# The retention norm and its gate inside the attention stage: tanh from PSUM and Newton steps on GpSimd

## The chip, the cores and the metric

The kernel runs on all 8 cores of one Trainium2 chip, each core with its own program execution and no exchange between them. The metric is the device time in microseconds of the slowest core. The engines are named PE (TensorE), DVE (VectorE), ACT (ScalarE), POOL (GpSimd) and SP (SyncE).

## The reference

One decoder layer on x of 1024 tokens and 1024 channels, float32. One projection of the normed stream feeds two mixers, attention with three branches (compressed, selected, window) and a chunkwise retention. The part that the change touches is the end of the retention:

```python
ret = _retention(q_r, k_r, v_r.reshape(B, S, N_HEADS_R, VAL_DIM_R))
ret = (ret - jnp.mean(ret, -1, keepdims=True)) * lax.rsqrt(jnp.var(ret, -1, keepdims=True) + EPS)
y_r = (jax.nn.silu(g_r.astype(jnp.float32)) * ret.reshape(B, S, -1)).astype(x.dtype)
m_a, m_b = jnp.split(jax.nn.sigmoid(m_logit), 2, axis=-1)
mix = (m_a * (y_a @ w_branch_a[l]) + m_b * (y_r @ w_branch_b[l])) @ w_out[l]
```

There are 4 retention heads of 256 values. The mean and the variance are taken per row and head. `g_r` is 1024 columns of the projection, `h @ w`, where h is x times a per-row factor (the reciprocal root of its mean square) and a gain. After the mixers come an output projection, a norm, and a SwiGLU feed-forward part of 2816 columns.

## The kernel before

Each core computes 128 rows of the output, its own chunk (`OWN`), and everything of the earlier rows that these need. Weights arrive in blocks of 128x2048 floats (1 MB). SP loads them in one fixed order into a ring of slots; a load into a slot waits until PE has finished with the block that was there (`multiplied`). ACT rounds each block to a high part, and DVE or POOL subtracts to get the low part; every product is three matmuls (`matmul3`, L329 to L331).

The work comes in four stages, each written out for every engine (`stage1_pe` and so on); an engine runs its own list strictly in order, and semaphores tie the lists together. Stage 3 is the attention over 16 heads in 64 steps, `STEPS`. In step s PE turns four 128x128 tiles of probabilities (`probs_pe`, L1219), computes the scores of a later head in every second step (`scores_pe`), multiplies probabilities and values in every second step (`pv_pe`), and does a few blocks of other projections as filling (`fill_pe`): first the retention gate in two tiles of 512 columns, then the merge gates in four, then branch b in two. `FILL_TO` spreads the filling over the steps. It comes to 8, 11, 12, 13, 14, 14, 15, 16, 16, 18, 19 and so on for steps 1 to 11, and `FILLED_AT`, the step in which a tile is full, begins -1, 8, 16, 25. All tiles of the filling use one PSUM bank, `F_BANK`; PE waits for `fill_out` before it starts the next tile.

The tiles turned in step s go through ACT (`probs_act`, the high part, L1291) and DVE (`probs_dve`, the low part, L1297), in two buffers: `probs_pe` of step s waits for DVE's low part of step s - 2. ACT also computes the exponentials (`exp_act`, L1306) after DVE's maximum (`max_dve`), and POOL multiplies the window and compressed probabilities by their weights (`weigh_pool`, L1420) four or more steps ahead of PE. `weigh_pool` stands in steps 3, 7, 11, ..., the copies of queries (`query_pool`, L984) in steps 1, 5, 9, .... Half splits of weights (`half_split_act` L288, `half_split_pool` L312) stand for block 20 in POOL's steps 3 and 4, for 21 in 4 and 5, for 22 in 7 and 8, for 23 in 12 and 13; on ACT they stand one step ahead. `pair_add` (L1355) is in step 11.

The retention norm lies in between. DVE takes the statistics in steps 2 to 5 and aggregates in step 6 (`norm_stats_dve`, L1082 and L1084). `NORM_AT` is 9. In step 9 ACT takes the square root (L1374) and the SiLU of the whole gate (L1376), which need other activation tables than the exponential; in step 10 DVE takes the reciprocal (L1088) and minus mean times reciprocal (L1090) in `norm_dve`; in steps 11 to 14 ACT scales and shifts one head each (`norm_act`, L1095); in step 13 POOL multiplies by the gate (`norm_pool`, L1103). ACT fetches a full filling tile out of PSUM with `fill_act` (L1327), at the head of the step after the one that filled it. ACT's list for one step is, in order: `fill_act`, `probs_act`, `exp_act`, `pair_hi_act`, root and SiLU, `norm_act`, half splits. DVE's is: `weights_dve`, `probs_dve`, `max_dve`, `pair_sum_dve`, statistics, `norm_stats_dve`, `norm_dve`.

Of the kernel before, what the change touches and what calls it, by code (L numbers as in the profile page):

```python
# [14 lines left out]
FR = mybir.dt.float32r  # L15
ALU = mybir.AluOpType
# [3 lines left out]
P = 128  # L20
# [8 lines left out]
HALF = 512  # L29
# [5 lines left out]
RH = 4  # L35
# [59 lines left out]
def layer(nc, xt_d, x_d, w_d, const_d, rope_d, pad_d, gain_d, out_d):  # L95
    with ExitStack() as ctx:
# [20 lines left out]
        aqscale = tile(ctx, "att_query_scale", [1])  # L117
# [531 lines left out]
        def stage1_sp(sp):  # L649
# [42 lines left out]
        bn, agg, ln_ve, ln_std, ln_rs, ret_ln = (  # L692
            sem("ret_bn"), sem("ret_agg"), sem("ret_var"), sem("ret_std"), sem("ret_rstd"), sem("ret_normed"))
# [212 lines left out]
        def stage2_act(act):  # L906
# [20 lines left out]
            act.wait_ge(q_scale, 1)  # L927
# [70 lines left out]
        def stage2_dve(dve):  # L998
# [15 lines left out]
            dve.wait_ge(kr_roped, CH)  # L1014
            nc.vector.tensor_scalar(qscale[:], const[:, C_DQ:C_DQ + RH], rs_own, None, ALU.mult).then_inc(q_scale, 1)
# [61 lines left out]

        def norm_stats_dve(dve):

            dve.wait_ge(bn, RH)  # L1080
            for h in range(RH):
                nc.vector.bn_aggr(mv[:, h, :], bst[:, h, :]).then_inc(agg, 1)  # L1082
            dve.wait_ge(agg, RH)
            nc.vector.tensor_scalar(lnv[:, 0, :], mv[:, :, 1], EPS, None, ALU.add).then_inc(ln_ve, 1)  # L1084

        def norm_dve(dve):
            dve.wait_ge(ln_std, 1)
            nc.vector.reciprocal(lnv[:, 2, :], lnv[:, 1, :]).then_inc(ln_rs, 1)  # L1088
            dve.wait_ge(ln_rs, 1)
            nc.vector.scalar_tensor_tensor(out=lnv[:, 0, :], in0=mv[:, :, 0], scalar=-1.0, in1=lnv[:, 2, :],  # L1090
                                           op0=ALU.mult, op1=ALU.mult).then_inc(ln_rs, 1)

        def norm_act(act, h):
            act.wait_ge(ln_rs, 2)
            nc.scalar.activation(ret[:, h, :], ret[:, h, :], ACT.Identity, bias=lnv[:, 0, h:h + 1],  # L1095
                                 scale=lnv[:, 2, h:h + 1]).then_inc(ret_ln, 1)

        def norm_pool(pool):

            pool.wait_ge(ret_ln, RH)  # L1100
            pool.wait_ge(r_silu, 1)
            flat = ret[:].rearrange("p h e -> p (h e)")
            nc.gpsimd.tensor_tensor(flat, flat, glog[:], ALU.mult).then_inc(r_y, 1)  # L1103
# [46 lines left out]
        fill_out, r_silu, r_y = sem("fill_out"), sem("ret_silu"), sem("ret_y_done")  # L1150
# [34 lines left out]
        assert max(SPLIT_AT.values()) + 1 < STEPS  # L1185
        NORM_AT, TURN_AT = FILLED_AT[1] + 1, (FILLED_AT[3] + 1, FILLED_AT[4] + 1)
# [236 lines left out]
        def stage3_pool(pool):  # L1423
# [5 lines left out]
            for s in range(STEPS):  # L1429
# [14 lines left out]
        def stage3_dve(dve):  # L1444
            for s in range(STEPS):
                if s % 2 == 1 and s >= 3 and s - 2 + 8 <= STEPS:
# [16 lines left out]
                if s == NORM_AT + 1:  # L1463
                    norm_dve(dve)
# [465 lines left out]
```

## Time and profile before

| what | us |
|---|---|
| median of 3 runs (lowest, highest) | 506.95 (505.89, 509.23) |
| profiled execution, its own time | 509.57 |
| its span, slowest core (core 1) | 507.8 |
| spans of the other cores | 499.7 to 505.5 |
| busy in the span: PE, DVE, ACT, POOL | 467.1, 351.5, 310.8, 238.8 |

The span runs from the first to the last instruction of a core; the time is a little more. Busy time of PE is the time in which a matmul was under way, so PE can be busy and slow: the granted clock, given as a share of 2.4 GHz, tells which. Positions in the timeline are microseconds from the span's start, and other cores reach the same work at positions up to some microseconds earlier.

### The profile page before, as it was taken

To read this page: it belongs to the slowest core of one execution; us is meant where nothing else is said; L and a number is where in the kernel's file an instruction comes from. 1 tells how busy PE (TensorE), PEld (TensorE's weight loads), DVE (VectorE), ACT (ScalarE), POOL (GpSimd) and SP (SyncE) were. 2 spreads that over 40 slices of the span, in tenths; PEclk is the share of its full clock that TensorE was granted. 3 is DMA by queue.
4 is the path that set the end of the run, shared out by engine and by line. 5 is a ranking of instruction groups with operands and counts; after the bars stand their busy time and mean duration, and the time that the engine had idled before them with its cause. 6 is when DMAs were issued, how large, how long until landed. Compare 5 with 4: busy or idle time off the path is not lost.

```text
span 507.8 us, 6780 instructions; the slowest of 8 cores (499.7 to 507.8 us)
## 1 busy us (share of the span) xinstructions
PE 467.1 (92%) x2461; PEld 390.5 (77%) x2461; DVE 351.5 (69%) x521; ACT 310.8 (61%) x495; POOL 238.8 (47%) x223
## 2 busy tenths in 40 slices
PE   1898999999999988999959999999899699999985
PEld 0686888888887878998848888888675588887764
DVE  2449648547328979766766687767567999878875
ACT  3456343242225664877978688787765768667772
POOL 1159736536434337867587789576961200000000
PEclk9899999999999999999997999999989899999999
DMA  7966220220034799824231323354659999999961
GB/s 188 319 216 217 83 85 4 80 83 6 36 121 143 223 310 277 252 84 165 103 146 25 143 84 132 119 183 150 201 200 321 339 310 320 347 336 343 342 254 41
DMA packets 15473, 93.08 MB, mean 183 GB/s; under 512 B 2000, under 2 KB 2128, under 8 KB 5968
## 3 DMA queue, kind: packets, MB, share of 16 engines
q1 hardware_dynamic: 14256, 88.67, 51.9%
q0 software_dynamic: 1184, 3.98, 3.1%
q8 instruction: 20, 0.33, 0.3%
q14 instruction: 13, 0.11, 0.1%
HBM read 90.25 MB, written 0.52 MB: 179 GB/s over the span
## 4 chain that ended last, share of the span: by engine, by line
PE 67%; DMA 12%; DVE 9%; ACT 5%; issue 3%; POOL 2%; SPq 2%; DVEq 0%; ACTq 0%; POOLq 0%
PE ps L329 18%; PE ps L331 17%; PE ps L330 17%; DMA w_raw_ring<-weights 8%; DMA rope_tables<-rope 4%; PE ps L1237 3%; PE ps L1219 3%; DVE w_lo_ring L325 3%; PE ps L1198 2%; PE ps L1195 2%; PE ps L744 1%; DVE probs_T_lo_even L1297 1%; DVE neg_max L1395 1%; ACT w_hi_ring L288 1%; DVE ret_ln L1090 1%
## 5 line engine op out<-in xcount | busy, mean ns | idle before, releaser
L325 DVE TENSOR_TENSOR w_lo_ring<-w_raw_ring,w_hi_ring 128x2048 fp32r<-128x2048 f32 (+1 forms) x35 | 84.2, 2419 | 18.2 <-ACT w_hi_ring L282 18.0
L282 ACT ACTIVATE w_hi_ring<-w_raw_ring 128x2048 fp32r<-128x2048 f32 (+1 forms) x38 | 70.9, 1875 | 24.3 <-DMA w_raw_ring<-weights 24.3
L312 POOL TENSOR_TENSOR w_lo_ring<-w_raw_ring,w_hi_ring 128x1024 fp32r<-128x1024 f32 x30 | 71.2, 2387 | 0.7 <-ACT w_hi_ring L288 0.5
L329 PE MATMUL ps<-w_hi_ring,x_T_hi_odd 128*128 128x512 f32 (+2 forms) x172 | 65.0, 378 | 3.6 <-DVE w_lo_ring L325 3.6
L331 PE MATMUL ps<-w_lo_ring,x_T_hi_odd 128*128 128x512 f32 (+2 forms) x172 | 63.3, 368 | 0.0
L330 PE MATMUL ps<-w_hi_ring,x_T_lo_odd 128*128 128x512 f32 (+2 forms) x172 | 63.3, 368 | 0.0
L540 DVE SCALAR_TENSOR_TENSOR ret_state_pre<-ps,const_table,ret_state_pre 128x512 f32<-128x512 f32 x48 | 33.1, 751 | 28.6 <-PE ps L331 28.6
L329 PEld LDWEIGHTS ps<-w_hi_ring,x_T_hi_odd 128*128 128x128 f32 x172 | 33.1, 192 | 9.2 <-issue 3.4
L1297 DVE TENSOR_TENSOR probs_T_lo_even<-ps,probs_T_hi_even 128x512 fp32r<-128x512 f32 x32 | 22.0, 686 | 25.1 <-ACT probs_T_hi_even L1291 25.1
L1420 POOL TENSOR_TENSOR probs_win_cmp<-probs_win_cmp,row_weight 128x640 f32<-128x640 f32 (+1 forms) x32 | 24.1, 775 | 31.6 <-DVE row_weight L1411 31.6
L329 PE MATMUL ps<-w_hi_ring,x_T_hi_even 128*128 128x512 f32 x64 | 26.1, 407 | 13.6 <-DVE w_lo_ring L555 11.3
L329 PE MATMUL ps<-w_hi_ring,rows_T_hi 128*128 128x512 f32 x88 | 37.0, 421 | 1.5 <-DVE rows_T_lo L1512 1.4
L331 PEld LDWEIGHTS ps<-w_lo_ring,x_T_hi_odd 128*128 128x128 f32 x172 | 32.7, 190 | 5.6
L330 PEld LDWEIGHTS ps<-w_hi_ring,x_T_lo_odd 128*128 128x128 f32 x172 | 33.0, 192 | 4.4
L330 PE MATMUL ps<-w_hi_ring,rows_T_lo 128*128 128x512 f32 x88 | 35.8, 407 | 0.0
L331 PE MATMUL ps<-w_lo_ring,rows_T_hi 128*128 128x512 f32 x88 | 35.6, 405 | 0.0
L288 ACT ACTIVATE w_hi_ring<-w_raw_ring 128x1024 fp32r<-128x1024 f32 x30 | 31.7, 1061 | 3.3 <-DMA w_raw_ring<-weights 3.3
L1297 DVE TENSOR_TENSOR probs_T_lo_odd<-ps,probs_T_hi_odd 128x512 fp32r<-128x512 f32 (+1 forms) x32 | 17.6, 554 | 13.6 <-ACT probs_T_hi_odd L1291 13.5
L331 PE MATMUL ps<-w_lo_ring,x_T_hi_even 128*128 128x512 f32 x64 | 26.1, 408 | 0.0
L330 PE MATMUL ps<-w_hi_ring,x_T_lo_even 128*128 128x512 f32 x64 | 25.9, 405 | 0.0
L329 PEld LDWEIGHTS ps<-w_hi_ring,x_T_hi_even 128*128 128x128 f32 x64 | 12.5, 196 | 16.5 <-issue 14.0
L325 DVE TENSOR_TENSOR w_lo_last<-w_raw_last,w_hi_last 128x2048 fp32r<-128x2048 f32 x10 | 22.8, 2287 | 3.5 <-ACT w_hi_last L282 3.3
(334 smaller groups left out, 1340.7 us busy)
## 6 DMA issues: line engine op xcount, KB each, us to landing
w_raw_ring<-weights SPq DMA_DIRECT2D x52, 1024.0 KB, 8.4
w_raw_last<-weights SPq DMA_DIRECT2D x11, 1024.0 KB, 12.6
w_raw_late<-weights SPq DMA_DIRECT2D x6, 1024.0 KB, 12.1
x_rows<-x SPq DMA_DIRECT2D x8, 512.0 KB, 4.0
x_T_raw<-x_T SPq DMA_DIRECT2D x6, 512.0 KB, 4.9
w_raw_more<-weights SPq DMA_DIRECT2D x2, 1024.0 KB, 9.9
gain_rows<-gains POOLq DMA_DIRECT2D x3, 512.0 KB, 9.7
rope_tables<-rope SPq DMA_DIRECT2D x1, 1152.0 KB, 21.8
```

The lines of the kernel that those rows point to most:

```text
L282: nc.scalar.activation(split_of(b)[0], raw_of(b), ACT.Copy).then_inc(block_hi, 1)
L288: done = nc.scalar.activation(split_of(b)[0][:, at], raw_of(b)[:, at], ACT.Copy)
L312: done = nc.gpsimd.tensor_tensor(lo[:, at], raw_of(b)[:, at], hi[:, at].bitcast(F32), ALU.subtract)
L325: nc.vector.tensor_tensor(lo, raw_of(b), hi.bitcast(F32), ALU.subtract).then_inc(block_lo, 1)
L329: nc.tensor.matmul(out, xh_, wh_, start=first, stop=False)
L330: nc.tensor.matmul(out, xl_, wh_, start=False, stop=False)
L331: return nc.tensor.matmul(out, xh_, wl_, start=False, stop=last)
L540: nc.vector.scalar_tensor_tensor(out=G[:, f, :], in0=ps[:, 5 + i % 3, :], scalar=g, in1=G[:, f, :], op0=ALU.mult, op1=ALU.add).then_inc(g_ ...
L1219: mm = nc.tensor.transpose(ps[0:w, T_BANK + s % 2, j * P:(j + 1) * P], (Ps if kind == "sel" else Pw)[:, p % 3, kb * P:kb * P + w], ident)
L1237: mm = nc.tensor.matmul(ps[:, O_BANK, at].rearrange("p (a n) -> p a n", a=2), v, part[u % 2][0:w, :, j * P:(j + 1) * P], start=g in (0, 2) ...
L1297: nc.vector.tensor_tensor(ptl[u % 2][:, s % 2, 0:w], ps[:, T_BANK + s % 2, 0:w], pth[u % 2][:, s % 2, 0:w].bitcast(F32), ALU.subtract).the ...
L1420: done = nc.gpsimd.tensor_tensor(x, x, w, ALU.mult)
```

## The change

- The gate is no longer SiLU over the whole tile. With z the raw product in PSUM and r0 the row's factor, SiLU(r0 z) is r0 z / 2 times (1 + tanh(r0 z / 2)). ACT writes tanh with scale `half_rs` (r0 / 2) out of PSUM, DVE adds 1 and multiplies by the same PSUM tile (`gate_dve`). `fill_out` now comes from DVE for the two gate tiles. The factor r0 / 2 goes into the norm's scale.
- The reciprocal root of the variance is no longer a square root on ACT and a reciprocal on DVE. DVE adds EPS and makes a first guess on the bits of the float (one more operation, in step 6), and POOL refines it in three Newton steps of four operations each, in steps 7, 8 and 9 (`newton_pool`), and folds r0 / 2 and the mean in with three more in step 10 (`fold_pool`). All of them work on 128x4.
- `norm_act`, in the same steps 11 to 14, waits for the fold.
- DVE makes `half_rs` (two one-column operations) in stage 2.

```diff
         def norm_stats_dve(dve):
...
-            nc.vector.tensor_scalar(lnv[:, 0, :], mv[:, :, 1], EPS, None, ALU.add).then_inc(ln_ve, 1)
-
-        def norm_dve(dve):
-            dve.wait_ge(ln_std, 1)
-            nc.vector.reciprocal(lnv[:, 2, :], lnv[:, 1, :]).then_inc(ln_rs, 1)
+            nc.vector.tensor_scalar(v_, mv[:, :, 1], EPS, None, ALU.add).then_inc(ln_rs, 1)
             dve.wait_ge(ln_rs, 1)
-            nc.vector.scalar_tensor_tensor(out=lnv[:, 0, :], in0=mv[:, :, 0], scalar=-1.0, in1=lnv[:, 2, :],
-                                           op0=ALU.mult, op1=ALU.mult).then_inc(ln_rs, 1)
+            nc.vector.tensor_scalar(r_.bitcast(I32), v_.bitcast(I32), -0.5, float(0x5f3759df), ALU.mult, ALU.add)\
+                .then_inc(ln_rs, 1)
+        def newton_pool(pool, i):
+            pool.wait_ge(ln_rs, 2 + 4 * i)
+            nc.gpsimd.tensor_tensor(t_, r_, r_, ALU.mult).then_inc(ln_rs, 1)
+            pool.wait_ge(ln_rs, 3 + 4 * i)
+            nc.gpsimd.tensor_tensor(t_, t_, v_, ALU.mult).then_inc(ln_rs, 1)
+            pool.wait_ge(ln_rs, 4 + 4 * i)
+            nc.gpsimd.tensor_scalar(t_, t_, -0.5, 1.5, ALU.mult, ALU.add).then_inc(ln_rs, 1)
+            pool.wait_ge(ln_rs, 5 + 4 * i)
+            nc.gpsimd.tensor_tensor(r_, r_, t_, ALU.mult).then_inc(ln_rs, 1)
+        def fold_pool(pool):
+            pool.wait_ge(ln_rs, 2 + 4 * NEWTON)
+            nc.gpsimd.tensor_tensor(v_, r_, half_rs[:, 1:2].to_broadcast([P, RH]), ALU.mult).then_inc(ln_fold, 1)
+            nc.gpsimd.tensor_tensor(r_, r_, half_rs[:, 0:1].to_broadcast([P, RH]), ALU.mult).then_inc(ln_fold, 1)
+            pool.wait_ge(ln_fold, 2)
+            nc.gpsimd.tensor_tensor(v_, v_, mv[:, :, 0], ALU.mult).then_inc(ln_fold, 1)
         def norm_act(act, h):
-            act.wait_ge(ln_rs, 2)
+            act.wait_ge(ln_fold, 3)
...
         def norm_pool(pool):
             pool.wait_ge(ret_ln, RH)
-            pool.wait_ge(r_silu, 1)
+            pool.wait_ge(fill_out, 2)
...
+            if FILLERS[j] == "gate":
+                nc.scalar.activation(glog[:, j * HALF:(j + 1) * HALF], ps[:, F_BANK, :], ACT.Tanh, scale=half_rs[:, 0:1]).then_inc(g_tanh, 1)
+                return
...
+        def gate_dve(dve, j):
+            at = slice(j * HALF, (j + 1) * HALF)
+            dve.wait_ge(g_tanh, j + 1)
+            nc.vector.scalar_tensor_tensor(out=glog[:, at], in0=glog[:, at], scalar=1.0, in1=ps[:, F_BANK, :],
+                                           op0=ALU.add, op1=ALU.mult).then_inc(fill_out, 1)
...
-                if s == NORM_AT:
-                    act.wait_ge(ln_ve, 1)
-                    nc.scalar.activation(lnv[:, 1, :], lnv[:, 0, :], ACT.Sqrt).then_inc(ln_std, 1)
-                    act.wait_ge(fill_out, 2)
-                    nc.scalar.activation(glog[:], glog[:], ACT.Silu).then_inc(r_silu, 1)
...
+                if s in range(3 + RH, 3 + RH + NEWTON):
+                    newton_pool(pool, s - 3 - RH)
+                if s == 3 + RH + NEWTON:
+                    fold_pool(pool)
...
         def stage3_dve(dve):
             for s in range(STEPS):
+                for j in range(FILLERS.count("gate")):
+                    if s - 1 == FILLED_AT[j]:
+                        gate_dve(dve, j)
...
-                if s == NORM_AT + 1:
-                    norm_dve(dve)
```

On POOL, `newton_pool` and `fold_pool` stand after the step's `query_pool`, `pair_add`, `weigh_pool` and `pair_lo`, and ahead of its half splits.

## Rows read from the trace of the kernel before

**Rows 1.** The page's first line: span and cores.

```profile
span 507.8 us, 6780 instructions; the slowest of 8 cores (499.7 to 507.8 us)
```

**Rows 2.** Busy time by stretch, core 1: length, engines (instructions), PE clock, DMA share, GB/s.

```profile
core 1: us, PE busy (x) PEld busy (x) DVE busy (x) ACT busy (x) POOL busy (x), PEclk, DMA share, GB/s
266.00:272.00 6.00, 6.00 (x25) 5.37 (x24) 3.31 (x8) 5.44 (x12) 2.93 (x3) 0.52 0.05 22
...
275.00:300.00 25.00, 24.25 (x155) 20.53 (x154) 18.27 (x49) 19.67 (x40) 21.96 (x20) 1.00 0.36 127
```

**Rows 3.** Timeline of PE, steps 12, 13, 14, 16; then core 2, steps 14, 16.

```profile
259.79 0.63 PE L1219 MATMUL ps<-const_table,probs_win_cmp 128*128 128x128 f32 x4 [1.93 <-DVE probs_T_lo_odd L1297]
...
265.70 1.09 PE L1219 MATMUL ps<-const_table,probs_win_cmp 128*128 128x128 f32 x4 [3.56 <-DVE probs_T_lo_odd L1297]
...
269.57 0.63 PE L1219 MATMUL ps<-const_table,probs_win_cmp 128*128 128x128 f32 x2
...
274.52 0.60 PE L1219 MATMUL ps<-const_table,probs_sel 128*128 128x128 f32 x4
...
265.39 0.38 PE L1219 MATMUL ps<-const_table,probs_win_cmp 128*128 128x128 f32 x2
...
269.35 0.60 PE L1219 MATMUL ps<-const_table,probs_sel 128*128 128x128 f32 x4
```

**Rows 4.** Timeline of DVE, core 1: start, length, what, wait before it.

```profile
234.96 0.69 DVE L1297 TENSOR_TENSOR probs_T_lo_even<-ps,probs_T_hi_even 128x512 fp32r<-128x512 f32 x1 [1.38 <-ACT probs_T_hi_even L1291]
...
249.12 1.42 DVE L1084 TENSOR_SCALAR ret_ln<-ret_mean_var 128x4 f32<-128x4 f32 x1
...
258.95 0.69 DVE L1297 TENSOR_TENSOR probs_T_lo_odd<-ps,probs_T_hi_odd 128x512 fp32r<-128x512 f32 x1 [3.05 <-ACT probs_T_hi_odd L1291]
...
260.62 3.94 DVE L1090 SCALAR_TENSOR_TENSOR ret_ln<-ret_mean_var,ret_ln 128x4 f32<-128x4 f32 x1
```

**Rows 5.** Timeline of ACT, core 1.

```profile
233.76 0.69 ACT L1327 ACTIVATE ret_gate<-ps,rstd 128x512 f32<-128x512 f32 x1 [0.62 <-PE ps L331]
...
254.56 1.28 ACT L1374 ACT_TABLE_LOAD   x1
...
259.42 1.28 ACT L1306 ACT_TABLE_LOAD   x1
...
264.60 0.60 ACT L1095 ACTIVATE ret_y<-ret_y,ret_ln 128x256 f32<-128x256 f32 x1 [2.70 <-DVE ret_ln L1090]
...
266.05 0.57 ACT L1291 ACTIVATE probs_T_hi_even<-ps 128x512 fp32r<-128x512 f32 x1
```

**Rows 6.** Timeline of POOL, core 1.

```profile
246.64 1.51 POOL L1420 TENSOR_TENSOR probs_win_cmp<-probs_win_cmp,row_weight 128x640 f32<-128x640 f32 x2 [8.97 <-DVE row_weight L1411]
248.11 7.10 POOL L312 TENSOR_TENSOR w_lo_ring<-w_raw_ring,w_hi_ring 128x1024 fp32r<-128x1024 f32 x3
...
257.75 1.51 POOL L1420 TENSOR_TENSOR probs_win_cmp<-probs_win_cmp,row_weight 128x640 f32<-128x640 f32 x2
259.21 4.68 POOL L312 TENSOR_TENSOR w_lo_ring<-w_raw_ring,w_hi_ring 128x1024 fp32r<-128x1024 f32 x2
263.83 0.29 POOL L984 CAST q_hi_one<-q_hi_lo 64x128 fp32r<-64x128 f32 x1
264.08 0.45 POOL L1355 TENSOR_TENSOR att_y_T<-att_y_near,att_y_far 128x128 f32<-128x128 f32 x1
```

**Rows 7.** POOL's groups by shape: busy us, mean ns, idle before.

```profile
L1420 POOL TENSOR_TENSOR probs_win_cmp<-probs_win_cmp,row_weight 128x640 f32<-128x640 f32 x16 | 20.1, 1255 | 31.6 <-DVE row_weight L1411 31.6
...
L602 POOL TENSOR_TENSOR k_rows<-k_rows,rope_tables 128x256 f32<-128x256 f32 x8 | 6.8, 846 | 0.6
...
L1420 POOL TENSOR_TENSOR probs_win_cmp<-probs_win_cmp,row_weight 128x64 f32<-128x64 f32 x16 | 4.7, 295 | 0.0
...
L1924 POOL MEMSET const-float32-0.0<- 128x1 f32 x1 | 0.1, 93 | 0.2 <-issue 0.2
```

**Rows 8.** The costliest groups of the page, DVE: weight splits and a product from PSUM.

```profile
L325 DVE TENSOR_TENSOR w_lo_ring<-w_raw_ring,w_hi_ring 128x2048 fp32r<-128x2048 f32 (+1 forms) x35 | 84.2, 2419 | 18.2 <-ACT w_hi_ring L282 18.0
...
L540 DVE SCALAR_TENSOR_TENSOR ret_state_pre<-ps,const_table,ret_state_pre 128x512 f32<-128x512 f32 x48 | 33.1, 751 | 28.6 <-PE ps L331 28.6
```

More of the change, by code:

```diff
@@ L15 @@
 FR = mybir.dt.float32r
+I32 = mybir.dt.int32
 ALU = mybir.AluOpType
@@ L116, in layer @@
         qscale = tile(ctx, "query_scale", [RH])
-        aqscale = tile(ctx, "att_query_scale", [1])
+        aqscale, half_rs = tile(ctx, "att_query_scale", [1]), tile(ctx, "half_rstd", [2])
         tot = tile(ctx, "row_stats", [16])
@@ L691, in layer @@
         in_done, im_out, o_done, o_out = sem("ret_inner_done"), sem("ret_inner_out"), sem("ret_o_done"), sem("ret_o_out")
-        bn, agg, ln_ve, ln_std, ln_rs, ret_ln = (
-            sem("ret_bn"), sem("ret_agg"), sem("ret_var"), sem("ret_std"), sem("ret_rstd"), sem("ret_normed"))
+        bn, agg, ln_rs, ln_fold, ret_ln = (
+            sem("ret_bn"), sem("ret_agg"), sem("ret_rstd_steps"), sem("ret_rstd_folded"), sem("ret_normed"))
         rs_own = rstd[:, OWN:OWN + 1]
@@ L926, in stage2_act @@
             act.wait_ge(multiplied, n_mult(B_QR + 1))
-            act.wait_ge(q_scale, 1)
+            act.wait_ge(q_scale, 3)
             for h in range(RH):
@@ L1014, in stage2_dve @@
             dve.wait_ge(kr_roped, CH)
+            for i, half in enumerate((0.5, -0.5)):
+                nc.vector.tensor_scalar(half_rs[:, i:i + 1], rs_own, half, None, ALU.mult).then_inc(q_scale, 1)
             nc.vector.tensor_scalar(qscale[:], const[:, C_DQ:C_DQ + RH], rs_own, None, ALU.mult).then_inc(q_scale, 1)
@@ L1076, in stage2_dve @@
             weights_dve(dve, 1, 1)
+        v_, t_, r_ = (lnv[:, i, :] for i in range(3))
         def norm_stats_dve(dve):
@@ L1149, in layer @@
         g_exp, g_one, g_inv, g_ok = sem("gate_exp"), sem("gate_one"), sem("gate_sigmoid"), sem("gate_valid")
-        fill_out, r_silu, r_y = sem("fill_out"), sem("ret_silu"), sem("ret_y_done")
+        fill_out, g_tanh, r_y = sem("fill_out"), sem("ret_gate_tanh"), sem("ret_y_done")
         q_zero, q_one = sem("q_zeros_set"), sem("q_ones_set")
@@ L1185, in layer @@
         assert max(SPLIT_AT.values()) + 1 < STEPS
+        NEWTON = 3
         NORM_AT, TURN_AT = FILLED_AT[1] + 1, (FILLED_AT[3] + 1, FILLED_AT[4] + 1)
@@ L1324, in fill_act @@
             else:
-                dst, scale = (glog if FILLERS[j] == "gate" else mlog)[:], rs_own
+                dst, scale = mlog[:], rs_own
             at = j - FILLERS.index(FILLERS[j])
             nc.scalar.activation(dst[:, at * HALF:(at + 1) * HALF], ps[:, F_BANK, :], ACT.Copy, scale=scale).then_inc(fill_out, 1)
+        def gate_dve(dve, j):
[3 more added lines that the diff above has]
+                                           op0=ALU.add, op1=ALU.mult).then_inc(fill_out, 1)
         def pair_hi_act(act, pair):
```

## The prediction

> **What bounds the kernel now.** I begin with the spans of the cores [rows 1]. The profiled execution has a span of 507.8 us and a time of 509.57 us, so 1.8 us lie around the span; its time is 2.6 us above the median of the runs shown, 506.95 us. I work on the profiled one and take the difference over to the median. Differences under 1% (5.07 us) count as no change, about what a measurement of this kernel can tell.
>
> The change touches the attention stage, so the table of stretches comes next [rows 2]. From 275 to 300 us TensorE (PE) is busy 24.25 of 25 us at full granted clock: there PE sets the pace, and what arrives late at the start of this stretch stays late, since its weight loads are triggered by blocks that PE has finished. In 266 to 272 us the granted clock is 0.52, so PE ran at 1.2 GHz and not 2.4.
>
> Why it does so stands in PE's timeline [rows 3]. The transposes of one step (`probs_pe`, L1219) mark where a step starts. Step 12 starts at 259.79 after 1.93 us of waiting, step 13 at 265.70 after 3.56 us; both waited for VectorE's (DVE's) low part of an earlier step (L1297). Step 14 starts at 269.57 and step 16 at 274.52.
>
> DVE's timeline [rows 4] and ScalarE's (ACT's) [rows 5] tell who held DVE. ACT runs three table loads between 254.56 and 260.70 (square root, SiLU, exponential again; the first and the last are shown), and DVE idles 3.05 us to 258.95 behind them. That is step 12's wait. Then DVE's L1090, a multiplication on 4 columns, takes 3.94 us instead of some 0.2, from 260.62 to 264.56. That is step 13's wait, and ACT's first `norm_act` waits 2.70 us for it as well, to 264.60.
>
> Last, GpSimd's (POOL's) timeline [rows 6]. From 246.64 to 264.53 POOL has no gap at all: a weighting for step 3, three halves of weight splits, a query copy and a split (not shown), the weighting of step 7 at 257.75, two halves for steps 7 and 8 at 259.21, the query copy of step 9 at 263.83, ended at 264.12, and `pair_add` of step 11. So POOL is some 8 us behind PE: it starts step 7's work at 257.75, when PE is in step 11. L1090 ended 0.03 us after this run of POOL did. This backlog decides the forecast.
>
> **The change, part by part.**
>
> *Removed from ACT:* three table loads of 1.28 us [rows 5], a square root and the SiLU. It is 3.85 us for the loads alone. PE saw 1.93 us of it as a wait.
>
> *Removed from DVE:* the reciprocal and L1090 (3.94 us). If nothing took their place, PE would save 3.56 us.
>
> *Newton steps and fold, on POOL.* They are 3 times 4 operations and 3 more, 15 in all, on 4 columns, at POOL's steps 7, 8, 9 and 10. POOL has no operation of 4 columns in the trace. From above: the smallest two-input operation has 64 columns and 295 ns [rows 7]; with 0.075 us for each wait on its own result (0.6 us for 8 waits in the row of L602) it makes 0.37 x 15 = 5.6 us. From below: a one-column fill takes 93 ns, and 15 make 1.4 us. The two shapes of L1420 give a slope of (1255 - 295) / 576 = 1.67 ns a column, and so a fixed part of 188 ns and 195 ns at 4 columns. That is the nearest price, as it is the same operation: 15 x 0.195 + 14 x 0.075 = 3.9 us.
>
> What matters is where they stand. POOL's order is fixed, and everything that came before `pair_add` still comes before the fold. Step 9's query copy ended at 264.12. With 3.9 us for the new operations the fold ends at 268.0; with 0.3 us more for the gate (below), at 268.3. ACT's `norm_act(0)`, in ACT's step 11, waits for the fold. It started at 264.60 before, and is now at 268.3, 3.7 us later: the three table loads are gone, and the wait behind them is longer. Behind this wait ACT holds a half split and its high part of step 12 [rows 5], then `norm_act(1)`, another half split and the high part of step 13; PE needs DVE's low part of step 12 for its step 14.
>
> *So PE:* it gets through steps 12 and 13 early, since their inputs come from ACT work ahead of the wait, and then waits at step 14. Step 12's high part ended at 266.62 and now ends at 270.3; DVE's low part takes 0.69 and PE begins step 14 at about 271.1, against 269.57. Steps 14 and 15 take 3.96 us at 2.4 GHz (core 2, 265.39 to 269.35, whose clock was full there [rows 3]). What PE does at 1.2 GHz after its wait comes on top. In core 1 the low stretch cost 6 x (1 - 0.52) = 2.9 us [rows 2], in core 2 nothing behind step 13. PE's new wait, from about 264.5 to 271, is longer than the old one, so I go nearer to core 1 and take 2.2. Step 16 then starts at 271.1 + 3.96 + 2.2 = 277.3, against 274.52: 2.8 us later.
>
> *Gate through tanh.* ACT's tanh of 128x512 replaces a scaled copy of the same shape (0.69 us at 233.76 [rows 5]), priced the same. DVE gets two products of 128x512 with one operand out of PSUM. The like is L540 with 751 ns [rows 8]. The first stands in DVE's step 0. There DVE idled 1.38 us until 234.96 for ACT [rows 4]; the tanh ends at about 234.45, the product at 235.25, and the low part of step 0 is 0.3 us late. This goes through the maximum and the exponential to POOL's start at 246.64, hence the 0.3 above. From below it is 0, where that chain has slack, from above the whole 0.75. The second stands in step 9 and is late inside the time in which PE will wait anyway: nothing. `half_rs` is two one-column operations in stage 2, among DVE's weight splits, in front of which DVE idles 18.2 us in all, 18.0 of them for ACT [rows 8]: nothing, at most 0.4.
>
> *The second operation on v (bits to a first guess) on DVE,* of 4 columns. Its like is L1084, which took 1.42 us while POOL ran a half split and ended with it (250.54; POOL began its split at 248.11 and takes 2.37 each [rows 4, 6]). The new one starts in the next half split and should take 2.3 us, or 4.6 if it loses one more. Steps 9 to 13 of PE are late by that. Without its two waits step 13 would start at 265.70 - 1.93 - 3.56 = 260.2 and end some 2 us later, at 262.2; with 2.3 to 4.6 on top it ends at 264.5 to 266.8, still ahead of 271.1: nothing. If the wait at step 14 did not exist, it would cost 2.3. The Trainium skill, page "SBUF — State Buffer", section "SBUF: two separate sides", says that VectorE and GpSimd hold a shared pair of ports exclusively for a whole instruction when VectorE has two SBUF inputs or a two-port mode. L1084's and L1090's durations agree.
>
> **Sum:** + 2.8 us, from 509.57 to 512.4 in the profile's terms and from 506.95 to 509.7 on the median. With its own bounds (Newton part 1.4 to 5.6 us instead of 3.9; clock 0 to 2.9 instead of 2.2; gate 0 to 0.75) the low end is 2.8 - 2.5 - 2.2 - 0.3 = -2.2 us and the high end 2.8 + 1.7 + 0.7 + 0.45 = +5.7 us, so 504.8 to 512.6 us.
>
> **The rivals.**
>
> *A: the fold is not waited for, and the stalls simply go.* PE loses 1.93 and 3.56 us of waits and the 2.9 us of the low clock, 8.4 us, and pays 0.3 and 0.75 for the gate: 7.3 us less, 499.7. For it: ACT and DVE really are freed of 3.85 and 4.1 us. Against it: POOL's gapless run to 264.53. It would need POOL to reach step 10 before about 261, with 17.5 us of unchanged work ahead of it.
>
> *B: small operations on GpSimd cost far more than the fixed part of the larger ones.* The mechanism is the same, the fold later. The limit of 5.07 us is passed when the 15 operations take 2.3 us more than my 3.9, so 0.41 us each with their waits. At 0.45 us each, what `pair_add` takes for 128 columns [rows 6], and 0.075 us of wait, they make 7.9 us: 4.0 more, and +6.8 in all, 513.8. Against it: the 64-column row at 295 ns.
>
> *C: tanh isn't in the table that is loaded for the exponential.* Then each gate tile brings two table loads, 2.57 us. In step 0 they lie in front of the high part on which DVE and PE wait and delay POOL's run as well: 2.6 us more, 512.3. In step 9 they fall in the wait. The change then doesn't do what it says. The trace of before holds no tanh and tells nothing of this. The Trainium skill, page "ScalarE: Activation LUTs", section "Table sets: the hidden batching unit", lists tanh in the exponential's set, which speaks against C; the same page prices a switch at 2.66 us with a drain, where the rows show a load of 1.28 and the next activation 0.02 us behind it.
>
> **How the numbers follow.** Forecast 0.68, A 0.08, B 0.14, C 0.05, others 0.05. The forecast's own range holds mostly within 1%, with 0.04 of it above. Faster by over 1%: A, 0.08, and 0.01 of others. Slower by over 1%: B 0.12, C 0.03, the forecast's tail 0.04, together 0.19. Within 1%: 0.72. The range goes from 504.5 to 513.5 us: it leaves out A and the far half of B.
>
> **What would show it.** In the profile after: no table load in ACT between 233 and 370 us; POOL's 15 operations of 0.2 us split by the half splits, the fold's end at 268 us; ACT's `norm_act(0)` waiting for it over 4 us; PE without a wait at step 13 but with one of about 6 us at step 14, step 16 at about 277. The forecast is wrong if the fold ends before 262, or if PE's longest wait in this part is under 2 us.

## The result and the profile after

The changed kernel takes 511.97 us (median of 6 runs, 511.32 to 514.44) against 506.95 us (505.89 to 509.24) for the kernel before: a ratio of 1.0108, 95% interval 1.0085 to 1.013, so 5.0 us slower by the medians and 5.5 by the ratio. Some executions of every kernel here have the cores of one die at a lower granted clock and take longer, and the ratios leave them out. The forecast was 509.7 us with a range of 504.5 to 513.5. The range holds the result; the size is 2.3 us short. The profiled execution took 513.05 us.

The page's first line of the changed kernel, against [rows 1]:

```profile
span 511.3 us, 6793 instructions; the slowest of 8 cores (502.2 to 511.3 us)
```

The slowest core is now core 6 and was core 1, so starts are compared as distances from the start of step 0, or as means over the 8 cores. Step 0 starts here at (before, core 1, then changed, core 6):

```profile
233.56 0.60 PE L1219 MATMUL ps<-const_table,probs_sel 128*128 128x128 f32 x4
...
232.71 0.60 PE L1240 MATMUL ps<-const_table,probs_sel 128*128 128x128 f32 x4
```

First GpSimd's timeline of the changed kernel, against [rows 6]; the columns are start, length, engine, line, operation, and in brackets the idle time before it with its releaser.

```profile
245.91 1.51 POOL L1445 TENSOR_TENSOR probs_win_cmp<-probs_win_cmp,row_weight 128x640 f32<-128x640 f32 x2 [9.04 <-DVE row_weight L1436]
...
258.44 0.19 POOL L1097 TENSOR_TENSOR ret_ln<-ret_ln 128x4 f32<-128x4 f32 x1
258.71 0.20 POOL L1099 TENSOR_TENSOR ret_ln<-ret_ln 128x4 f32<-128x4 f32 x1
259.01 0.19 POOL L1101 TENSOR_SCALAR ret_ln<-ret_ln 128x4 f32<-128x4 f32 x1
259.28 0.20 POOL L1103 TENSOR_TENSOR ret_ln<-ret_ln 128x4 f32<-128x4 f32 x1
259.43 2.39 POOL L313 TENSOR_TENSOR w_lo_ring<-w_raw_ring,w_hi_ring 128x1024 fp32r<-128x1024 f32 x1
...
266.86 0.20 POOL L1111 TENSOR_TENSOR ret_ln<-ret_ln,ret_mean_var 128x4 f32<-128x4 f32 x1
267.01 0.45 POOL L1385 TENSOR_TENSOR att_y_T<-att_y_near,att_y_far 128x128 f32<-128x128 f32 x1
```

The run starts 13.20 us after step 0 (13.08 before) and has again no idle time in it. Its new members are four operations of 0.19 to 0.20 us with starts 0.27 to 0.30 us apart, three times, each group behind a half split or a weighting. The fold ends at 267.06.

ScalarE's timeline of the changed kernel, against [rows 5]; between 230 and 290 us it has no table load.

```profile
232.90 0.69 ACT L1344 ACTIVATE ret_gate<-ps,half_rstd 128x512 f32<-128x512 f32 x1 [0.64 <-PE ps L332]
...
267.10 0.60 ACT L1115 ACTIVATE ret_y<-ret_y,ret_ln 128x256 f32<-128x256 f32 x1 [6.61 <-POOL ret_ln L1111]
268.55 0.57 ACT L1312 ACTIVATE probs_T_hi_even<-ps 128x512 fp32r<-128x512 f32 x1
```

The first `norm_act` starts 0.04 us behind the fold, after a wait of 6.61 us. VectorE's timeline of the changed kernel, against [rows 4]:

```profile
233.62 0.69 DVE L1356 SCALAR_TENSOR_TENSOR ret_gate<-ret_gate,ps 128x512 f32<-128x512 f32 x1 [0.91 <-ACT ret_gate L1344]
234.23 0.68 DVE L1318 TENSOR_TENSOR probs_T_lo_even<-ps,probs_T_hi_even 128x512 fp32r<-128x512 f32 x1
...
248.38 1.41 DVE L1089 TENSOR_SCALAR ret_ln<-ret_mean_var 128x4 f32<-128x4 f32 x1
249.83 2.29 DVE L1091 TENSOR_SCALAR ret_ln<-ret_ln 128x4 int32<-128x4 int32 x1
...
269.15 0.69 DVE L1318 TENSOR_TENSOR probs_T_lo_even<-ps,probs_T_hi_even 128x512 fp32r<-128x512 f32 x1 [8.90 <-ACT probs_T_hi_even L1312]
```

The tanh and the product stand where the forecast put them, and the first guess (L1091) takes the 2.29 us of a half split's rest. Step 12's low part comes at 269.15, behind ScalarE. TensorE's timeline of the changed kernel, steps 9, 12, 13, 14 and 16, against [rows 3]:

```profile
252.91 0.63 PE L1240 MATMUL ps<-const_table,probs_sel 128*128 128x128 f32 x4 [1.97 <-DVE probs_T_lo_odd L1318]
...
259.48 0.60 PE L1240 MATMUL ps<-const_table,probs_win_cmp 128*128 128x128 f32 x4
261.65 0.60 PE L1240 MATMUL ps<-const_table,probs_win_cmp 128*128 128x128 f32 x4
269.99 0.66 PE L1240 MATMUL ps<-const_table,probs_win_cmp 128*128 128x128 f32 x2 [6.10 <-DVE probs_T_lo_even L1318]
...
276.83 0.60 PE L1240 MATMUL ps<-const_table,probs_sel 128*128 128x128 f32 x4
```

The waits at steps 12 and 13 are gone and one of 6.10 us stands at step 14. What it does to the granted clock stands in the stretches of core 6, against [rows 2] (columns as there):

```profile
264.00:270.00 6.00, 0.01 (x1) 0.04 (x1) 0.85 (x2) 2.90 (x5) 3.06 (x10) 0.67 0.32 137
270.00:277.00 7.00, 7.00 (x28) 6.16 (x29) 4.03 (x12) 6.30 (x16) 5.43 (x5) 0.55 0.02 5
277.00:284.00 7.00, 7.00 (x46) 6.01 (x45) 5.75 (x14) 5.01 (x9) 7.00 (x6) 1.00 0.34 123
```

TensorE stands idle for 6 us, then works at 1.2 GHz for nearly all of the next 7 (0.55), and from 277 on at 2.4 GHz. From step 14 to 16 it takes 6.84 us here.

**A first look at where the time is.** I took from every core's timeline the end of stage 1 (the start of the last L540 of before, L541 after), and the starts of steps 0, 16 and 63. Means over 8 cores, in us, each from one profiled execution; the experiments stand in it already:

| kernel | stage 1 ends | to step 0 | steps 0 to 16 | steps 16 to 63 | from 63 to the end |
|---|---|---|---|---|---|
| before | 158.5 | 73.9 | 39.7 | 94.3 | 136.4 |
| before, second profile (e8) | 158.5 | 74.1 | 40.1 | 93.9 | 136.1 |
| after | 159.6 | 73.3 | 43.4 | 94.2 | 135.9 |
| e1 norm 6 steps later | 160.0 | 73.8 | 36.2 | 95.9 | 135.5 |
| e2 no Newton steps | 159.7 | 73.8 | 39.2 | 95.1 | 136.0 |
| e3 six Newton steps | 160.5 | 73.9 | 46.8 | 93.9 | 136.1 |
| e4 first guess on GpSimd | 160.3 | 73.4 | 44.0 | 93.9 | 136.2 |
| e5 late norm, chain in one slot | 161.0 | 74.0 | 33.0 | 96.5 | 137.0 |
| e6 gate alone | 160.4 | 73.9 | 40.2 | 94.4 | 136.9 |
| e7 Newton alone | 160.8 | 73.8 | 43.3 | 94.1 | 136.7 |
| e9 before + 2 floats | 159.5 | 73.4 | 38.9 | 94.7 | 135.8 |
| e12 before + 15 floats | 160.2 | 73.5 | 39.7 | 94.8 | 135.5 |
| e10 after, no new tile | 157.7 | 73.3 | 43.4 | 93.9 | 135.5 |
| e11 e5, no new tile | 157.6 | 73.2 | 33.0 | 96.4 | 135.7 |

Against before, the changed kernel loses 3.7 us in steps 0 to 16, where the forecast looked, and 1.1 us in stage 1, in which the change touches no instruction. The table's total is 3.5 us longer, as the two profiled times are (513.05 and 509.57); the medians differ by 5.0. Rows of different chips compare only roughly: the medians of the kernel before on the chips of the experiments are 506.91, 508.66 and 505.98 us. So two things were to be settled: is it the chain on GpSimd that sets steps 0 to 16, and what slows stage 1?

### The profile page after: what moved, and what is told of

Read it like the earlier page. It is cut to its first block, busy times and chain, and to the rows that moved or that the text cites. A ratio compares the mean times of both kernels' runs of the same rounds, so it can differ in the third digit from the quotient of the medians.

```text
span 511.3 us, 6793 instructions; the slowest of 8 cores (502.2 to 511.3 us)
## 1 busy us (share of the span) xinstructions
PE 469.5 (92%) x2461; PEld 390.1 (76%) x2461; DVE 350.1 (68%) x524; ACT 305.6 (60%) x490; POOL 243.6 (48%) x238
## 4 chain that ended last, share of the span: by engine, by line
PE 61%; DMA 14%; DVE 7%; POOL 7%; ACT 6%; issue 3%; SPq 1%; DVEq 0%; ACTq 0%; POOLq 0%
PE ps L330 16%; PE ps L332 16%; PE ps L331 16%; DMA w_raw_ring<-weights 6%; DMA rope_tables<-rope 4%; DMA gain_rows<-gains 3%; POOL w_lo_ring L313 3%; PE ps L1258 3%; PE ps L1240 2%; PE ps L1219 2%; PE ps L745 1%; PE ps L1216 1%; ACT w_hi_ring L289 1%; DVE probs_T_lo_even L1318 1%; DVE w_lo_ring L326 1%
## 5 line engine op out<-in xcount | busy, mean ns | idle before, releaser
L326 DVE TENSOR_TENSOR w_lo_ring<-w_raw_ring,w_hi_ring 128x2048 fp32r<-128x2048 f32 (+1 forms) x35 | 82.3, 2366 | 16.4 <-ACT w_hi_ring L283 16.2
L541 DVE SCALAR_TENSOR_TENSOR ret_state_pre<-ps,const_table,ret_state_pre 128x512 f32<-128x512 f32 x48 | 33.1, 750 | 33.3 <-PE ps L332 33.3
L1240 PE MATMUL ps<-const_table,probs_win_cmp 128*128 128x128 f32 x96 | 16.3, 280 | 8.9 <-DVE probs_T_lo_even L1318 8.9
```

The lines of the kernel that those rows point to most:

```text
L326: nc.vector.tensor_tensor(lo, raw_of(b), hi.bitcast(F32), ALU.subtract).then_inc(block_lo, 1)
L541: nc.vector.scalar_tensor_tensor(out=G[:, f, :], in0=ps[:, 5 + i % 3, :], scalar=g, in1=G[:, f, :], op0=ALU.mult, op1=ALU.add).then_inc(g_ ...
L1240: mm = nc.tensor.transpose(ps[0:w, T_BANK + s % 2, j * P:(j + 1) * P], (Ps if kind == "sel" else Pw)[:, p % 3, kb * P:kb * P + w], ident)
```

## The experiments

Ratios are to the kernel before, run on the same chip as the experiment; e1 to e4 shared one chip, e5 to e8 one, and e9 to e12 one.

**e1: nobody waits for the fold in time.** The norm's four activations move from ScalarE's steps 11 to 14 to 17 to 20, and the gate's product behind them.

```diff
-                if s in range(NORM_AT + 2, NORM_AT + 2 + RH):
-                    norm_act(act, s - NORM_AT - 2)
+                if s in range(NORM_AT + 8, NORM_AT + 8 + RH):
+                    norm_act(act, s - NORM_AT - 8)
...
-                if s == NORM_AT + RH:
+                if s == NORM_AT + 8 + RH:
```

> Theory (the fold's wait sets the end): with norm_act in steps 17 to 20 the fold (POOL, some 34.4 us behind step 0) is done when ACT asks for it (step 17 starts over 35 us behind step 0 and norm_act comes later still). PE's 6.1 us wait at step 14 goes, and with it most of the 1.2 GHz stretch in steps 14 and 15; the 2.0 us wait at step 9 behind DVE's operation on the bits stays. Steps 0 to 16 take 36 to 37 us (43.4 changed, 39.6 before, means over the cores), so about 3 us less than before: 503 to 505 us. Rival (POOL's backlog or the clock loses the time wherever the norm stands): the wait moves to steps 17 to 20, and the time stays at 510 to 513 us.

Measured: 1.0012 (0.9993 to 1.0031). Steps 0 to 16 take 36.2 us, 7.2 less than in the changed kernel, so the wait for the fold did hold TensorE. But not all of it comes back. A new wait stands in the table of waits, 252 to 285 us, of e1 (columns: engine, tile, line, releaser: us in total, times, longest):

```profile
PEld ps L1240 <- issue: 4.1, 4, 2.4
DVE probs_T_lo_odd L1318 <- ACT probs_T_hi_odd L1312: 3.1, 1, 3.1
...
ACT rows_T_hi L1361 <- POOL att_y_T L1385: 2.1, 1, 2.1
```

ScalarE waits 2.1 us for `pair_add`, which stands behind the Newton steps in GpSimd's order: the next consumer of the same late engine. No run shows how much of the rest is due to this wait. Steps 16 to 63 are 1.6 us longer than before, and stage 1 1.5 us. At 507.36 us the time is 2.4 us above the end of what I expected.

**e2 and e3: no Newton step, and twice as many.** e2 leaves out the twelve operations (its deviation is the bare first guess); e3 makes two steps in each place.

```diff
-            pool.wait_ge(ln_rs, 2 + 4 * NEWTON)
+            pool.wait_ge(ln_rs, 2)
...
-                if s in range(3 + RH, 3 + RH + NEWTON):
-                    newton_pool(pool, s - 3 - RH)
```

```diff
-                    newton_pool(pool, s - 3 - RH)
+                    newton_pool(pool, 2 * (s - 3 - RH))
+                    newton_pool(pool, 2 * (s - 3 - RH) + 1)
```

> Leaves out the three Newton steps; the first guess is folded in as it is. Theory (the 12 operations on POOL count one for one, through the fold): they take 12 x 0.28 = 3.4 us, the fold ends 3.4 us earlier and the kernel is 3 to 3.5 us faster than the changed one: 508.5 to 509 us. Rival (the half splits in front of the fold, or DVE, would hold ACT anyway): less than 1.5 us faster, above 510.5 us.

> Six Newton steps instead of three, two in each of POOL's steps 7, 8 and 9. Theory: 3.4 us more for the fold and 3 to 3.5 us more for the kernel, 515 to 515.5 us. Rival (GpSimd's small operations are hidden, and the 5 us come from the gate on DVE or from the clock): 511.5 to 512.5 us.

Measured: 1.0057 (1.0039 to 1.0075) and 1.0196 (1.0175 to 1.0217), that is 509.14 and 516.18 us (medians) on a chip where before takes 506.91. Steps 0 to 16 take 39.2, 43.4 and 46.8 us with 0, 12 and 24 operations: 4.2 and 3.4 us for twelve of them, where GpSimd's timeline makes one 0.20 us and the step from one to the next 0.28. The longest wait of ScalarE goes the same way, in the tables of waits, 252 to 285 us, of e2:

```profile
ACT ret_y L1115 <- POOL ret_ln L1111: 3.2, 1, 3.2
```

of the changed kernel:

```profile
ACT ret_y L1115 <- POOL ret_ln L1111: 6.6, 1, 6.6
PE ps L1240 <- DVE probs_T_lo_even L1318: 6.1, 1, 6.1
```

and of e3:

```profile
ACT ret_y L1115 <- POOL ret_ln L1111: 9.6, 1, 9.6
PE ps L1240 <- DVE probs_T_lo_even L1318: 8.3, 1, 8.3
```

So the chain's length passes to the end about one for one (7.0 us between e2 and e3 for 24 operations of 0.28), and the small operations cost what the forecast took, not rival B's 0.41 us. e2 shows something more: with no Newton step at all and steps 0 to 16 as long as before, the kernel is still 2.2 us slower.

**e4: the first guess on GpSimd,** at the head of the Newton steps, so that VectorE is not held for it.

```diff
-            dve.wait_ge(ln_rs, 1)
-            nc.vector.tensor_scalar(r_.bitcast(I32), v_.bitcast(I32), -0.5, float(0x5f3759df), ALU.mult, ALU.add)\
...
+        def seed_pool(pool):
+            pool.wait_ge(ln_rs, 1)
+            nc.gpsimd.tensor_scalar(r_.bitcast(I32), v_.bitcast(I32), -0.5, float(0x5f3759df), ALU.mult, ALU.add)\
```

> Moves the operation on the bits from DVE (step 6, 2.29 us beside POOL's half split) to POOL ahead of the first Newton step. Theory: PE's 2.0 us wait at step 9 goes, but PE only waits 2.0 us longer at step 14, and POOL's list is 0.27 us longer: 0 to 0.5 us slower than the changed kernel, 512 to 512.5 us. Rival (the wait at step 9 is paid in full): 2 us faster, 510 us.

Measured: 1.0129 (1.0109 to 1.015), 512.62 us. TensorE's wait of 1.97 us at step 9 is gone, and its wait at step 14 is longer for it, 8.4 us instead of 6.1, in the waits, 252 to 285 us, of e4:

```profile
ACT ret_y L1116 <- POOL ret_ln L1112: 8.9, 1, 8.9
PE ps L1241 <- DVE probs_T_lo_even L1319: 8.4, 1, 8.4
```

VectorE's 2.29 us were hidden by the later wait, as the forecast had it.

**e6 and e7: each half of the change alone.** e6 keeps the gate through tanh and takes the deviation by square root and reciprocal as before, with one more product for the half. e7 keeps the Newton steps and takes the gate by SiLU, with 1 and -1 in place of the halves.

```diff
+                if s == NORM_AT:
+                    act.wait_ge(ln_ve, 1)
+                    nc.scalar.activation(t_, v_, ACT.Sqrt).then_inc(ln_std, 1)
...
-                if s in range(3 + RH, 3 + RH + NEWTON):
-                    newton_pool(pool, s - 3 - RH)
```

```diff
+                if s == NORM_AT:
+                    act.wait_ge(fill_out, 2)
+                    nc.scalar.activation(glog[:], glog[:], ACT.Silu).then_inc(g_tanh, 1)
...
-                for j in range(FILLERS.count("gate")):
-                    if s - 1 == FILLED_AT[j]:
-                        gate_dve(dve, j)
```

> The gate through tanh alone, the norm by ACT's square root and DVE's reciprocal in steps 9 and 10 as before, with the factor r0 / 2 in one more DVE operation. Theory (the Newton steps on POOL cost it all, the gate nearly nothing): one table load and the SiLU less on ACT, one short DVE operation more beside POOL's splits: steps 0 to 16 take 38 to 40 us, 505.5 to 507.5 us. Rival (the gate's two products on DVE and the later release of the PSUM bank are part of the loss): 508.5 us or more.

> The Newton steps alone, in their places, with the fold's factors 1 and -1; the gate is SiLU on ACT in step 9 as before (two table loads). Theory: ACT waits for the fold over 6 us, which covers the two table loads and the SiLU (3.6 us): as the changed kernel, 511 to 512.5 us, steps 0 to 16 43 to 44 us. Rival (the tables still cost, on top of the fold): 513.5 us or more.

Measured: e6 1.0047 (1.003 to 1.0064), e7 1.0123 (1.0101 to 1.0145). The Newton steps alone give the whole of the longer steps 0 to 16 (43.3 us), the gate alone nothing that the table can tell from before (40.2 against 39.7 and 40.1). e7's time is above what I had expected: its ratio makes 513.2 us of 506.95, where the expectation ended at 512.5 and the rival, table loads paid on top, began at 513.5. Its interval overlaps the changed kernel's (1.0085 to 1.013), and its steps 0 to 16 are no longer, so nothing here shows the table loads being paid. Yet e6 is 2.4 us slower than before where I had expected it to be no slower; the table puts this in stage 1, 1.9 us longer. **e8**, the kernel before once more, says whether that is chance:

> The kernel before, unchanged, for a second profile. Stage 1, whose instructions the change doesn't touch, ended 158.5 us into the span (mean over the cores) in the profile of before and at 159.6 to 160.5 in the five profiles of changed kernels. If it is chance from execution to execution: 159 to 160.5 here. If something of the change (the new small tile shifts the tiles behind it) slows stage 1: 158 to 158.8 again. The time is 505.5 to 509 us.

Measured: 0.9992 (0.9976 to 1.0008), stage 1 at 158.5 us as in the first profile, on the chip of e5 to e7. The slower stage 1 belongs to the changed kernels.

**The trail in stage 1.** Its instructions are the same in all these kernels. The groups by shape, TensorE, 60 to 157 us, of the second profile of before (columns: line, engine, operation, tiles, shapes, count, then busy us and mean ns of one):

```profile
L329 PE MATMUL ps<-w_hi_ring,x_T_hi_odd 128*128 128x512 f32 x48 | 18.7, 389 | 0.0
```

and of the changed kernel:

```profile
L330 PE MATMUL ps<-w_hi_ring,x_T_hi_odd 128*128 128x512 f32 x48 | 19.0, 396 | 0.0
...
L330 PE MATMUL ps<-ret_k_hi,x_rows_hi 128*128 128x512 f32 x40 | 15.6, 391 | 0.0
```

Each matmul of the turned activations with a weight block takes 7 ns more, in every kernel that has the change's new tile (after, e1 to e7); those of `ret_k` with `x_rows` keep their 389 to 391 ns. Some 240 of the first kind in this window make 1.7 us. The one thing of the change that reaches stage 1 is `half_rstd`, a tile of 8 bytes a partition allocated behind the query scale: it moves every tile allocated after it. The last four runs test that.

```diff
 e9, on the kernel before (e12 with 15 in place of 2)
-        aqscale = tile(ctx, "att_query_scale", [1])
+        aqscale, pad = tile(ctx, "att_query_scale", [1]), tile(ctx, "spacer", [2])
 e10, on the changed kernel; e11 the same on e5
-        aqscale, half_rs = tile(ctx, "att_query_scale", [1]), tile(ctx, "half_rstd", [2])
-        tot = tile(ctx, "row_stats", [16])
+        aqscale, tot = tile(ctx, "att_query_scale", [1]), tile(ctx, "row_stats", [16])
+        half_rs = tot[:, 12:14]
```

> The kernel before, with one tile of two floats (8 bytes a partition) allocated behind the query scale and never used: no instruction changes, only the address of every tile allocated behind it. Theory (the address of the turned-activation tiles sets the rate of the 128x512 matmuls that hold them): stage 1's matmuls of 128x512 take 396 ns instead of 389, stage 1 ends at about 160.3 us instead of 158.5, and the time is the kernel before's plus about 2 us (ratio 1.003 to 1.005). Rival (the address is nothing, and something else in the changed kernels slows stage 1): 389 ns, stage 1 ends at 158.5, ratio 1.000 +- 0.002.

> As the last, with a spacer of 15 floats (60 bytes), which puts the start of the tiles behind it on a multiple of 64 bytes; in the kernel before they start 4 bytes behind one, in the changed one 12 bytes behind. If it is the alignment that counts, the matmuls take 389 ns or less and the time is that of before or below it (ratio 0.995 to 1.000); if every shift from the place of before costs (a matter of amount, or of which tiles share something), 396 ns and ratio 1.003 to 1.005; if the address is nothing, ratio 1.000.

> The changed kernel with its two halves of the reciprocal root in two free columns of the row statistics instead of a tile of their own, so that every tile behind lies where it lay before. Theory: stage 1's matmuls take 389 ns, stage 1 ends at 158.5, and the time is some 2 us below the changed kernel's: about 510, ratio 1.006 to 1.007, with steps 0 to 16 still 3.3 to 3.7 us longer than before. Rival: no difference from the changed kernel, ratio 1.010.

Measured: e9 1.0068 (1.0045 to 1.0091), e12 1.0074 (1.0045 to 1.0104), e10 1.0071 (1.0045 to 1.0097). An unused tile makes the kernel before 3.4 us slower, with not one instruction changed; that is more than I had expected, though the interval's lower end is inside. e12's ratio, too, lies above each of its three expectations. Not all of the 3.4 us is located: stage 1 ends 1.8 us later in e9 than in e10 on the same chip, and that chip has no profile of the kernel before to take the other stages from. The same group as above, of e9:

```profile
L329 PE MATMUL ps<-w_hi_ring,x_T_hi_odd 128*128 128x512 f32 x48 | 19.0, 396 | 0.0
```

of e12:

```profile
L329 PE MATMUL ps<-w_hi_ring,x_T_hi_odd 128*128 128x512 f32 x48 | 18.9, 394 | 0.0
```

and of e10, the change without its tile:

```profile
L330 PE MATMUL ps<-w_hi_ring,x_T_hi_odd 128*128 128x512 f32 x48 | 18.7, 389 | 0.0
```

In e10 stage 1 ends at 157.7 us (e9: 159.5, on the same chip) and steps 0 to 16 still take 43.4. Its ratio is 0.0037 below the changed kernel's, some 1.9 us; the two intervals overlap, so it is the matmuls' 389 ns that carry the verdict. What e12's expectation says of multiples of 64 bytes was worked out from the sizes of the tiles alone, and is wrong: in the built programs each tile starts on a multiple of 32 bytes. The address of `x_T_hi_odd` in them, with the matmul's time beside it:

```
before, e10     105088   389 ns
after, e9       105120   396 ns   (32 bytes on)
e12             105152   394 ns   (64 bytes on)
```

A start on a multiple of 64 is thus not enough (105152 is one). Nor is it the place of one tile by itself. The weight ring is allocated ahead of the new tile and does not move, while `x_T` does; `ret_k` and `x_rows` lie behind it and move together, and keep their time. The stages behind hold the same contrast with one turned tile, `rows_T_lo`, which moves: multiplied with the unmoved ring it slows, multiplied with the weight slots `last`, which move with it, it does not. All instructions on this tile, before and then changed (the three numbers are ns, shortest, median and longest):

```profile
L330 PE MATMUL ps<-w_hi_ring,rows_T_lo x88: 387/389/628, 335.4 to 488.4; 128*128 128x512 f32 x88
L330 PE MATMUL ps<-w_hi_last,rows_T_lo x28: 387/389/393, 392.2 to 479.7; 128*128 128x512 f32 x28
...
L331 PE MATMUL ps<-w_hi_ring,rows_T_lo x88: 392/396/628, 338.4 to 492.8; 128*128 128x512 f32 x88
L331 PE MATMUL ps<-w_hi_last,rows_T_lo x28: 387/389/396, 397.0 to 483.4; 128*128 128x512 f32 x28
```

e9 (395 and 389 ns) and e12 (394 and 389) show it as well. So what counts in these traces is how the two operands of a matmul lie to each other. Only shifts of 32 and 64 bytes were run; which distances are fast stays open. The slower matmuls are also not confined to stage 1, so part of what the tile costs can lie behind it.

**e5 and e11: the best placing that I found.** e5 has e1's late norm, and puts first guess, Newton steps and fold in GpSimd's step 11, behind `pair_add` and ahead of the weighting. e11 is e5 without the tile.

```diff
+                if s == 11:
+                    seed_pool(pool)
+                    for i in range(NEWTON):
+                        newton_pool(pool, i)
+                    fold_pool(pool)
...
-                if s in range(3 + RH, 3 + RH + NEWTON):
-                    newton_pool(pool, s - 3 - RH)
-                if s == 3 + RH + NEWTON:
-                    fold_pool(pool)
```

> norm_act in steps 17 to 20 as in the first experiment, and all of POOL's norm work (first guess on the bits, three Newton steps, fold) in its step 11, behind pair_add and ahead of the weighting, where POOL idled 4.53 us before. Theory (POOL's list is what delays the others: norm_act by the fold, and pair_add, on which ACT's pair_hi in step 13 waited 2.14 us in the first experiment, by the Newton steps ahead of it): both waits go, and the 2.0 us wait at step 9 as well. Steps 0 to 16 take 34 to 34.5 us (39.7 before), steps 16 to 63 are back from 95.9 to 94 to 95: 501 to 503 us. Rival (the first experiment's gain was lost to something else behind step 16, not to pair_add): steps 16 to 63 take 96 us or more, 504 us or more.

> The kernel with the late norm and the whole chain in GpSimd's step 11 (ratio 0.9957), with the halves in the row statistics as in the last. Theory: a further 2 us go, ratio 0.991 to 0.992, stage 1 ends at 158.5, steps 0 to 16 take 33 us. Rival: ratio 0.9957, as with the tile.

Measured: e5 0.9957 (0.9945 to 0.9969), e11 0.9922 (0.9898 to 0.9946), 501.40 us against 505.98: faster than both kernels by more than the intervals. The two intervals touch, so that e11 gains on e5 rests, as in e10, on the 389 ns and on stage 1. e5 fell short of its expectation: it takes 506.37 us on a chip where before takes 508.66 (504.8 by its ratio, against 501 to 503), and steps 16 to 63 take 96.5 us, as its rival had it. Steps 0 to 16 take 33.0 us in each core of both; the page's first line and GpSimd's timeline of e11:

```profile
span 499.2 us, 6793 instructions; the slowest of 8 cores (492.7 to 499.2 us)
```

```profile
262.38 0.46 POOL L1386 TENSOR_TENSOR att_y_T<-att_y_near,att_y_far 128x128 f32<-128x128 f32 x1
262.94 0.18 POOL L1092 TENSOR_SCALAR ret_ln<-ret_ln 128x4 int32<-128x4 int32 x1
...
266.99 0.20 POOL L1112 TENSOR_TENSOR ret_ln<-ret_ln,ret_mean_var 128x4 f32<-128x4 f32 x1
267.14 1.50 POOL L1446 TENSOR_TENSOR probs_win_cmp<-probs_win_cmp,row_weight 128x640 f32<-128x640 f32 x2
```

The chain takes 4.25 us, from 262.94 to 267.19, with `pair_add` ahead of it. Nobody waits for the fold, and ScalarE for `pair_add` 0.9 us at most. Of the 6.7 us that steps 0 to 16 gain on before, 2.1 are given back in steps 16 to 63, in e5 and e11 alike; e1 gives back 1.6. In the timelines it is idle time of TensorE: between the starts of steps 16 and 63 it waits 5.2 us in e11 and 3.3 before (means over the cores), 0.9 us more of it for ScalarE's `merge_gates`. The norm's four activations of 0.6 us on ScalarE have moved into that part, which makes 2.4 us, but no run moved them alone: that they are the reason is argued, not shown.

## Why the prediction came near, and where it missed

The chain from the Newton steps to TensorE is as forecast. That the range also held the time is in part luck: its room upwards was made for the Newton steps and the clock, and a loss fell into it that was not in the sum.

- **GpSimd's backlog decides: right.** No idle time in its run, and the fold ends 34.35 us after step 0. `norm_act(0)` started 31.04 us after step 0 before, so it is 3.3 us later (3.7 predicted). e2 and e3 show that this term passes to the end one for one, e7 that it is the Newton steps' alone.
- **Price of an operation of 4 columns: right.** 0.19 to 0.20 us and 0.08 to 0.10 for a wait on its own result, against 0.195 and 0.075.
- **The first product 0.3 us: too high, within its bounds of 0 and 0.75.** GpSimd's run starts 0.12 us later. The second, in step 9, was hidden (e6: steps 0 to 16 as before).
- **Table loads gone, tanh free of a load: right,** so rival C falls. The gates' 0.69 us is the copy's.
- **First guess on VectorE 2.3 us and absorbed: right.** 2.29 us; TensorE lost 1.97 us at step 9 and, as e4 shows, would have lost them at step 14 instead. Both of VectorE's 128x4 operations end within 0.05 us of a half split of GpSimd, after 1.41 and 2.29 us; on GpSimd (e4, e5 and e11) the first guess takes 0.18 us. The Trainium skill, page "SBUF — State Buffer", section "SBUF: two separate sides", has VectorE, with two SBUF inputs or in a two-port mode, and GpSimd exclude each other on a shared pair of ports for whole instructions. The durations agree with it; no row shows the mode.
- **Low clock after the wait, 2.2 us: right in the mean.** Steps 14 and 15 were put at 3.96 + 2.2 = 6.2 us; they take 6.1 in the mean over the cores, 5.5 to 6.8 one by one. Step 16 was put 43.7 us behind step 0 and starts 43.4 behind it in the mean.
- **The base of the difference: too long.** The +2.8 us were counted from core 1. Before, steps 0 to 16 took 37.8 to 41.0 us, and core 1 was the longest, with 4.96 us for steps 14 and 15 where the mean is 4.4. After the change all eight take 42.8 to 44.1. So the loss is 3.2 us from core 1 to core 6 and 3.7 in the mean, against 2.8 predicted.
- **The step that failed: "`half_rs` ... nothing, at most 0.4".** It priced the two instructions and not the tile. The instructions are indeed hidden: from stage 1 to step 0 e10, which has them, takes 73.3 us, and e9 and e12 on the same chip, which don't, 73.4 and 73.5. The tile's 8 bytes put some 7 ns on each matmul of the turned activations with the weight ring. e9 puts the tile at 3.4 us by itself (2.3 to 4.6), the pairs e10 and after, and e11 and e5, at some 1.9 and 1.8, with intervals that overlap or touch. The sizes don't add up exactly: e9's 3.4 and e10's 3.6 make 7.0, and the changed kernel is 5.0 to 5.5 slower. Without the tile, e10's +3.6 us (2.3 to 4.9) is what the forecast's +2.8 is to be measured by, and its interval holds it.
- **Rival A** fell: the fold was waited for. In e11, with the norm late and `pair_add` first, it is not: 4.0 us faster by its ratio, against A's 7.3. **Rival B** fell with the price of the small operations; the result comes near its 1% by another cause.

## What to carry to other kernels

Before work is moved to an engine "with room", read that engine's timeline at the very place: a share of 47% busy says nothing where it runs 17.5 us without a gap, and each 0.28 us of a dependent chain there reaches the end. Put such a chain behind the handovers that others wait for, and its consumer late enough; here that turned 1.1% slower into 0.4% faster (e5), and 0.8% with the tile gone (e11). And when a change adds a tile, compare the durations of instructions that it doesn't touch, and run the old kernel with the tile alone: here 8 bytes cost some 1.8 to 3.4 us, beside the chain's 3.7.

## What the runs showed of the hardware

- The duration of a 128x512 matmul depends on how its two operands lie to each other: with the weight ring in its place it takes 389 ns with the turned tile in its first place, 396 with that tile moved by 32 bytes, 394 by 64. It held in all 14 profiles: 389 in the four with the first place, 396 in the nine that are 32 bytes on, 394 in the one at 64. Where both operands moved together (`ret_k` with `x_rows`, `w_hi_last` with `rows_T_lo`) the 389 to 391 ns stay. Which distances are fast stays open.
- On GpSimd a two-input operation of 128x4 takes 0.20 us, and 0.28 from one start to the next in a dependent chain; the one-input operation on int32 takes 0.18.
- All eight cores take 33.0 us for steps 0 to 16 in e5 and e11; in e5's slowest core the longest wait of TensorE between 252 and 285 us is 0.8 us. The granted clock in e5 from 235 to 268 us is 1.00 in every core. Before, with waits of up to 3.56 us and stretches at 1.2 GHz, the same steps spread over 37.8 to 41.0 us.
